# Expert stage: a second pair of buffers for the indirectly loaded up weights, and token rows gathered two steps ahead

## The edit

A second pair of buffers for the more tiles' up weights is made from new memory and from the memory of two small tensors (square and stds) that had held two of the four gather buffers. Gathers therefore have two buffers, and run two steps ahead where they ran four. More tile o uses pair o % 2, loaded as soon as the up product of more tile o-2 is done, so one more tile earlier than before; the signal at half of the up product is gone. At the start two pairs are cleared and loaded, where it was one.

```diff
-ROWS_AHEAD = 4
+ROWS_AHEAD = 2
+MORE_AHEAD = 2
...
+        with nc.sbuf_tensor("square_stds", [P, 4 * T], F32) as self.square_stds:
+            pass
         self.square = sb("square", [P, 2, T])
         self.stds = sb("stds", [P, 2, T])
...
-        self.gather_rows = [t.rearrange("p a n -> p (a n)") for t in (g.mix[:, 0:2, :], g.mix[:, 2:4, :], g.square[:, :, :], g.stds[:, :, :])]
+        self.gather_rows = [t.rearrange("p a n -> p (a n)") for t in (g.mix[:, 0:2, :], g.mix[:, 2:4, :])]
...
-        more_ups = [sb(f"more_up{s}", [P, moe.UP])[:, :] for s in range(2)]
+        more_ups = [[sb(f"more_up{s}", [P, moe.UP])[:, :] for s in range(2)], [sb("more_up2", [P, moe.UP])[:, :], g.square_stds[:, :]]]
...
             def load_more_up(o):
+                if o >= MORE_AHEAD:
+                    pool.wait_ge(up_done, more_step[o - MORE_AHEAD] + 1)
                 for s in range(2):
-                    if o > 0:
-                        pool.wait_ge((up_half_done, up_done)[s], more_step[o - 1] + 1)
-                    nc.gpsimd.indirect_dma_start(out=more_ups[s], out_offset=None, in_=moe.w_up,
+                    nc.gpsimd.indirect_dma_start(out=more_ups[o % MORE_AHEAD][s], out_offset=None, in_=moe.w_up,
...
-            for here in more_ups:
-                nc.gpsimd.memset(here, 0.0).then_inc(cleared, 1)
-            pool.wait_ge(cleared, len(more_ups))
-            pool.wait_ge(more_rows, 3)
-            load_more_up(0)
+            for o in range(MORE_AHEAD):
+                for here in more_ups[o]:
+                    nc.gpsimd.memset(here, 0.0).then_inc(cleared, 1)
+                pool.wait_ge(cleared, 2 * o + 2)
+                pool.wait_ge(more_rows, 3)
+                load_more_up(o)
...
                 if n + ROWS_AHEAD < STEPS:
                     pool.wait_ge(turned, 2 * n + 2)
                     moe.gather(nc.gpsimd, n + ROWS_AHEAD)
-                for o in range(MORE - 1):
-                    if more_step[o] == n + 1:
-                        load_more_up(o + 1)
+                for o in range(MORE - MORE_AHEAD):
+                    if more_step[o] == n:
+                        load_more_up(o + MORE_AHEAD)
...
                 for k in range(KT):
                     if k % 4 == 0 and more is not None:
-                        pe.wait_ge(more_up_ready[k // 4], 16 * more + 16)
+                        pe.wait_ge(more_up_ready[more % MORE_AHEAD][k // 4], 16 * (more // MORE_AHEAD) + 16)
...
-                    if k == KT // 2 - 1:
-                        mm.then_inc(up_half_done, 1)
                 mm.then_inc(up_done, 1)
```

More of the change, by code:

```diff
@@ L3359, in stage_experts @@
         rows_step, more_rows = sem("rows_step"), sem("more_rows")
-        more_up_ready, more_down_ready = ([sem(f"more_{what}_ready{i}") for i in range(2)] for what in ("up", "down"))
-        up_half_done = sem("up_half_done")
+        more_up_ready = [[sem(f"more_up_ready{a}_{i}") for i in range(2)] for a in range(MORE_AHEAD)]
+        more_down_ready = [sem(f"more_down_ready{i}") for i in range(2)]
         turned, turn_read_act, turn_read_dve = sem("turned"), sem("turn_read_act"), sem("turn_read_dve")
@@ L3406, in load_more_up @@
             def load_more_up(o):
+                if o >= MORE_AHEAD:
+                    pool.wait_ge(up_done, more_step[o - MORE_AHEAD] + 1)
                 for s in range(2):
-                    if o > 0:
-                        pool.wait_ge((up_half_done, up_done)[s], more_step[o - 1] + 1)
-                    nc.gpsimd.indirect_dma_start(out=more_ups[s], out_offset=None, in_=moe.w_up,
+                    nc.gpsimd.indirect_dma_start(out=more_ups[o % MORE_AHEAD][s], out_offset=None, in_=moe.w_up,
                                                  in_offset=bass.IndirectOffsetOnAxis(ap=moe.more_up[:, s, o:o + 1], axis=0),
-                                                 bounds_check=2 * EXPERTS * P - 1, oob_is_err=False).then_inc(more_up_ready[s], 16)
+                                                 bounds_check=2 * EXPERTS * P - 1, oob_is_err=False).then_inc(more_up_ready[o % MORE_AHEAD][s], 16)
             def load_more_down(o):
@@ L3472, in up @@
                         more = more_at[place]
-                        weights.append(more_ups)
+                        weights.append(more_ups[more % MORE_AHEAD])
                 for k in range(KT):
                     if k % 4 == 0 and more is not None:
-                        pe.wait_ge(more_up_ready[k // 4], 16 * more + 16)
+                        pe.wait_ge(more_up_ready[more % MORE_AHEAD][k // 4], 16 * (more // MORE_AHEAD) + 16)
                     for half, w in zip(halves, weights):
```

## What the kernel has to compute

```
def hier_moe(h, w_rg, b_rg, w_re, b_re, w1e, w3e, w2e):
    t = h.reshape(-1, d)
    pg = jax.nn.softmax((t @ w_rg + b_rg).astype(f32), axis=-1)
    pg_top, g_idx = lax.top_k(pg, 1)
    ...
    pe_top, e_idx = lax.top_k(pe, TOP_K)
    ...
    flat_idx = g_idx * EXPERTS_PER_GROUP + e_idx
    cw = jnp.sum(jax.nn.one_hot(flat_idx, N_EXPERTS, dtype=f32) * wts[..., None], axis=1)
    out = jnp.zeros_like(t)
    for e in range(N_EXPERTS):
        he = jax.nn.silu(t @ w1e[e]) * (t @ w3e[e])
        out = out + cw[:, e:e + 1] * (he @ w2e[e])
    return out.reshape(bsz, seq, d)
```

## The kernel as it stood

| | before |
|---|---|
| median of three runs | 2619.19 us |
| the profiled execution: time, span | 2617.57 us, 2615.7 us |
| PE, busy share of the span | 95% |
| DMA, mean over the span | 128 GB/s |
| stretch 2300 to 2320 us (expert stage): PE busy, DMA share, GB/s | 17.85 of 20 us, 1.02, 420 |
| stretch 2420 to 2440 us: the same | 20.00 of 20 us, 1.01, 402 |
| stretch 2500 to 2520 us: the same | 18.59 of 20 us, 0.91, 341 |
| last up products, last down products of the stage end at | 2561.95 us, 2570.19 us |
| last scatter of rows, from its release to its landing, at 2571.73 us | 2.57 us |

### One profiled run, no edit

How to read it: one execution, slowest core, us unless ns; L and a number is a source line. 1 busy time by engine, 2 the same in 40 slices (tenths; PEclk the granted TensorE clock), 3 DMA queues, 4 the chain that set the end, 5 groups by cost and what they waited for, 6 DMA issues and landing times. The chain is left out here.

```text
span 2615.7 us, 38545 instructions
## 1 busy us (share of the span) xinstructions
PE 2480.9 (95%) x15234; PEld 1847.5 (71%) x15234; DVE 1123.4 (43%) x1566; ACT 952.4 (36%) x1386; POOL 1007.2 (39%) x499
## 2 busy tenths in 40 slices
PE   8999999999999999999999999999898999889997
PEld 5777787788877788777778877777586787533335
DVE  5544422566644633432456654333754414311113
ACT  5543532544432544343354442343423213211112
POOL 5232522444467432351344447642223432323320
PEclk9999999999999999999999999999999999899999
DMA  3111322222256211322222236422001214799992
GB/s 136 73 49 49 113 97 65 97 96 96 80 201 232 81 65 48 106 89 79 81 97 96 96 114 233 151 97 72 2 4 51 81 64 150 288 402 341 360 368 107
DMA packets 76281, 333.88 MB, mean 128 GB/s; under 512 B 17113, under 2 KB 21209, under 8 KB 51801
## 3 DMA queue, kind: packets, MB, share of 16 engines
q1 hardware_dynamic: 62336, 313.98, 33.4%
q0 software_dynamic: 13824, 18.19, 2.0%
HBM read 372.67 MB, written 16.78 MB: 149 GB/s over the span
## 5 line engine op out<-in xcount | busy, mean ns | idle before, releaser
L1742 DVE TENSOR_TENSOR hidden<-up_y 128x512 f32 x44 | 159.0, 3613 | 64.6 <-ACT up_y L1701 64.0
L229 PE MATMUL bank<-xn_r,weights_r 128*128 128x512 f32 x448 | 176.0, 393 | 0.0
L2226 DVE SCALAR_TENSOR_TENSOR xn<-mix,xn 128x1024 f32<-128x1024 f32 x64 | 100.3, 1568 | 125.8 <-DMA mix<-in_modulation 124.2
L1718 POOL TENSOR_TENSOR up_w_lo<-weights,up_w_hi 128x2048 fp32r<-128x2048 f32 x22 | 101.5, 4615 | 126.7 <-ACT up_w_hi L1689 126.7
L227 PE MATMUL bank<-xn_r,mix_r 128*128 128x512 f32 x352 | 140.7, 400 | 2.8 <-POOL up_xn_lo_r L363 2.6
L1718 POOL TENSOR_TENSOR mix_r<-weights,mix_r 128x2048 fp32r<-128x2048 f32 x20 | 92.4, 4620 | 131.1 <-ACT mix_r L1689 131.1
L229 PE MATMUL bank<-xn_r,up_w_lo 128*128 128x512 f32 x352 | 139.6, 396 | 0.0
L227 PE MATMUL bank<-xn_r,up_w_hi 128*128 128x512 f32 x352 | 139.0, 395 | 0.0
L229 PE MATMUL bank<-xn_r,mix_r 128*128 128x512 f32 x352 | 138.7, 394 | 0.0
L228 PE MATMUL bank<-up_xn_lo_r,mix_r 128*128 128x512 f32 x352 | 138.1, 392 | 0.0
L228 PE MATMUL bank<-up_xn_lo_r,up_w_hi 128*128 128x512 f32 x352 | 137.3, 390 | 0.0
(11 more groups left out here) (803 smaller groups left out, 7174.0 us busy)
## 6 DMA issues: line engine op xcount, KB each, us to landing
weights<-in_w_up SPq DMA_DIRECT2D x44, 1024.0 KB, 4.8
mix<-in_modulation SPq DMA_DIRECT2D x64, 512.0 KB, 4.8
weights<-in_w_xattn SPq DMA_DIRECT2D x24, 1024.0 KB, 4.9
weights<-in_experts_up SPq DMA_DIRECT2D x24, 1024.0 KB
moe_weights<-in_experts_up SPq DMA_DIRECT2D x24, 1024.0 KB
weights<-in_w_down SPq DMA_DIRECT2D x44, 512.0 KB, 3.7
rec_rkv<-in_experts_up SPq DMA_DIRECT2D x16, 1024.0 KB
weights<-in_w_attn SPq DMA_DIRECT2D x8, 1536.0 KB, 6.2
```

The source lines that it names most:

```text
L229: return nc.tensor.matmul(out, left.lo, right.hi, start=False, stop=last)
L1718: nc.gpsimd.tensor_tensor(w[s].lo, units.rows(s, 0, KT * W, 0, KT * W), w[s].hi, ALU.subtract).then_inc(w_split, 1)
L1742: nc.vector.tensor_tensor(h[:, bass.ds(2 * i + b // 2, 1), :], y[:, b - 1, :], y[:, b, :], ALU.mult).then_inc(h_done, 1)
L2226: g.nc.vector.scalar_tensor_tensor(self.product, self.rows[j % self.PLACES], 1.0, self.c, ALU.mult, ALU.mult, accum_out=g.mod[:, self.firs ...
```

## Timing with the edit

The kernel now needs 5.8% more time.

The changed kernel took 2768.26 us (median of six runs, 2764.87 to 2772.78) against 2618.98 us before: a ratio of 1.0576, 95% interval 1.056 to 1.0593, so 149 us slower. The forecast was 2653 us, with a range of 2610 to 2690 us.

The account below looks back on a forecast made before the run. TensorE was taken to set the expert stage's pace, 12 us a step without a wait. Late gathers add 44 us, fewer weight waits save 10 us: +34 us, so 2653 us, range 2610 to 2690 us.

Parts of the forecast that it names:

- The lead of two steps is too short: Expert stage: gather issued behind scatter and often a down load, only 3.1 us before the turn wants its rows.
- A loaded step waits about 4 us: TensorE at the turn: gather lands about 2479, rows wanted at 2474.7; estimated mean 2 us, over 22 steps 44 us.
- a flight of 7.4 us: Gather issued at 2471.59, assumed to land at 2479, some 2 us ahead of the up load in its queue.
- the halving for freer DMA engines: Expert stage: longer steps leave DMA engines freer, many steps wait little, so about 4 us becomes a 2 us mean.
- The last scatter's 2.57 us: Landing time of the last scatter, alone, cited as a reason that many steps will wait little.
- A step is 12 us of TensorE's work plus a wait: Expert stage: TensorE sets the pace, 12 us a step without a wait; late gathers add 2 us in the mean.
- The second pair of up buffers saves about 10 us: Expert stage: 8.9 us of waits for indirectly loaded weights go, some of 5.6 us for plain ones stays; gain about 10 us.

## Looking back

### Why the prediction was right in its direction and wrong in its size

The main cause of the 149 us is that each gather of token rows is issued only after the scatter of the step before, one up product ahead of the turn that reads the rows, and lands 8.6 us later (median), so that TensorE waits 117.2 us in 22 waits. Issuing the gather one step sooner, with the same two buffers and two pairs of up buffers, brought the time to 2621.1 us; cutting the gather buffers from four to two in the kernel before, and nothing else, brought it to 2759.0 us.

- *The lead of two steps is too short, since GpSimd issues the gather behind the scatter and often a down load.* Right, and the direction followed from it: TensorE waited for gathered rows at 22 turns, where the kernel before waited at none. It was not for want of a buffer, as both gather buffers stood empty when a gather was issued.
- *A loaded step waits about 4 us, but longer steps free the DMA engines, so the mean is 2 us and the sum 44 us.* This step failed. The mean wait was 5.3 us. The 4 us stood on a flight of 7.4 us; the median was 8.6 us. And the halving for freer DMA engines did not come: the DMA share of the stage did fall, from 0.89 to 0.62, but the gathers saw nothing of it. The down product that lets the scatter go, and with it the gather, also lets the plain loads go, for which SyncE waited 368.7 us in 21 waits: the share was 0.00 just before the end of a down product, and 0.74 to 1.01 over the flights of 21 of 22 gathers. Without the plain loads of experts 4 to 31 a gather landed after 3.2 us (four gathers, 3.16 to 3.33 us), and the kernel took 2619.9 us in one run. The Trainium skill, DMA: Bandwidth & Descriptors, section "Issuing engines are not separate DMA queues", says that transfers issued by different engines run on the same 16 DMA engines and interleave there; 3.2 us against 8.6 us is what that costs here. The last scatter's 2.57 us, on which the forecast leaned, was that of an idle moment (share 0.10 from 2571.7 to 2574.4 us).
- *A step is 12 us of TensorE's work plus a wait.* Incomplete. Gather, turn, down product, copy and scatter issue had become one closed round, with nothing of the up product in it; two rounds in the trace took 17.1 and 21.0 us. The up product runs inside the gather's flight.
- *Nothing was said of TensorE's clock.* This term was missing. TensorE idled 5.3 us in the mean ahead of 22 turns, and at 20 of these the granted clock was 0.50 or 0.51, that is 1.2 of 2.4 GHz: a turn took 1.97 us instead of 1.02, and turns and down products together 50.2 us more (18.1 and 32.1). With 20 idle calls ahead of each turn the down product ran in about 3.6 us again and the kernel took 2740.4 us in one run, 28 us less, though the gathers landed no sooner (median 9.1 us). The Trainium skill, TensorE: Matmul & The Clock Gate, section "HAM oscillation — how this bites in real kernels", describes a loop that waits for a transfer in every pass and starts each pass at the lower clock; the trace agrees, with 0.50 at the turns read.
- *The second pair of up buffers saves about 10 us.* The waits went, the gain did not follow. In the changed kernel all 14.5 us of waits for weights vanished, but so would they with one pair: the kernel with only its gather buffers cut, whose steps are as long, shows none either, and took 2759.0 us. With gathers in time (a third gather buffer, gathers three steps ahead, both pairs) the kernel was 4.7 us faster than before, a ratio of 0.9982 (0.9972 to 0.9992): the 8.9 us of waits for indirectly loaded weights went, but waits for plain weights on nearly full DMA engines (share 0.97 from 2300 to 2540 us) rose from 5.6 to 9.5 us.

In sum, 117.2 us of waits at the turns, 50.2 us of slower turns and down products, less 14.5 us of waits for weights, is 152.9 us against 147.3 us between the spans. The rest lies mostly outside the stage: from the start of its first up product to the end of its last down product the two traces differ by 152.0 us (308.5 and 460.5). Not settled is whether the second pair makes the kernel with late gathers slower at all: the medians differ by 9 us, but the intervals of the ratios overlap.

### What to carry to other kernels

A prefetch distance is worth the time between the place of issue in its engine's program and the first use, not the number of buffers: here two buffers sufficed once each gather was issued one step sooner, at the first issue behind the turn that emptied its buffer. Look for what else the event that releases a small transfer releases too: if it is a burst of large loads, take the landing time under full load, as the average share (0.62 here) hides it. A wait that returns in every step can cost more than itself, as the work behind it ran at the lower clock here (50.2 us of busy time beside 117.2 us of waits); price both.

### What was not expected of the hardware

A gather of at most 128 rows of 4 KB took 3.2 us to land beside no plain loads and 8.6 us (median, at most 11.8) beside them, although the DMA engines were on average only 0.62 busy. The granted clock stayed at 1.00 through the first part of a wait of 4.9 us (2463 to 2465 us), and was 0.50 for the turn that followed. A turn took 1.97 us whether the DMA share beside it was 0.00 or 1.05. Forty idle calls were 80 matmuls, 0.114 us each (9.13 / 80).
